# Opening of a hybrid encoder step: ones multiplied ahead of x, squares without adds on GpSimd, and a new order of statistics, keys and gates

**Profile.** How to read it: one execution, slowest core, us unless ns; L and a number is a source line. 1 busy time by engine, 2 the same in 40 slices (tenths; PEclk the granted TensorE clock), 3 DMA queues, 4 the chain that set the end, 5 groups by cost and what they waited for, 6 DMA issues and landing times.

```text
span 546.2 us, 14832 instructions; the slowest of 8 cores (542.2 to 546.2 us)
## 1 busy us (share of the span) xinstructions
PE 527.5 (97%) x5328; PEld 472.7 (87%) x5328; DVE 340.4 (62%) x637; ACT 279.6 (51%) x546; POOL 131.8 (24%) x279
## 2 busy tenths in 40 slices
PE   3999999999999999999999999999999999999995
PEld 2899999999999999999999999999987755555563
DVE  3858843887978667999999999048323311133333
ACT  5675633445446567776767766057134314334344
POOL 3100600313210122555555552012162000000001
PEclk9999999999999999999999999999999999999998
DMA  7954652022023399655555545577889988888871
GB/s 183 313 175 148 213 154 78 2 78 79 2 79 116 118 318 330 210 181 163 183 162 181 164 135 168 151 202 228 263 271 273 298 283 277 279 272 268 265 243 38
DMA packets 30905, 103.04 MB, mean 189 GB/s; under 512 B 3784, under 2 KB 6252, under 8 KB 30832
## 3 DMA queue, kind: packets, MB, share of 16 engines
q1 hardware_dynamic: 30096, 100.91, 59.0%
q0 software_dynamic: 592, 1.15, 0.8%
q10 hardware_dynamic: 144, 0.02, 0.0%
HBM read 100.17 MB, written 2.02 MB: 187 GB/s over the span
## 4 chain that ended last, share of the span: by engine, by line
PE 93%; DVE 2%; issue 1%; DMA 1%; ACT 1%; SPq 0%; DVEq 0%; ACTq 0%
PE ps L560 36%; PE ps L1469 20%; PE ps L1302 12%; PE ps L714 9%; PE ps L1240 3%; PE ps L603 2%; DMA w_raw<-in_w_tiles 1%; PE ps L755 1%; PE ps L1980 1%; PE ps L785 1%; PE ps L732 1%; DVE x_act_lo L1365 1%; PE ps L1668 1%; PE ps L786 1%; DVE w_lo L542 1%
## 5 line engine op out<-in xcount | busy, mean ns | idle before, releaser
L560 PE MATMUL ps<-x_act_hi,w_hi 128*128 128x274 f32 x488 | 142.6, 292 | 0.5 <-DVE x_act_lo L1365 0.5
L560 PE MATMUL ps<-x_act_lo,w_hi 128*128 128x274 f32 x488 | 141.8, 291 | 0.0
L560 PE MATMUL ps<-x_act_hi,w_lo 128*128 128x274 f32 x488 | 141.5, 290 | 0.0
L542 DVE TENSOR_TENSOR w_lo<-w_raw,w_hi 128x1024 fp32r<-128x1024 f32 (+1 forms) x102 | 121.6, 1214 | 5.8 <-ACT w_hi L533 5.7
L533 ACT ACTIVATE w_hi<-w_raw 128x1024 fp32r<-128x1024 f32 (+1 forms) x102 | 102.3, 1030 | 12.1 <-PE ps L560 10.7
L560 PEld LDWEIGHTS ps<-x_act_hi,w_hi 128*128 128x128 f32 x488 | 92.0, 189 | 0.8 <-issue 0.7
L560 PEld LDWEIGHTS ps<-x_act_lo,w_hi 128*128 128x128 f32 x488 | 92.5, 190 | 0.1
L560 PEld LDWEIGHTS ps<-x_act_hi,w_lo 128*128 128x128 f32 x488 | 92.1, 189 | 0.0
L1469 PE MATMUL ps<-w_raw,x_own_scaled 128*32 128x256 f32 (+1 forms) x1152 | 61.3, 362 | 0.0
L2081 DVE SCALAR_TENSOR_TENSOR conv_out<-up_cols,conv_taps,conv_out 128x82 f32<-128x82 f32 x88 | 21.0, 300 | 55.0 <-PE ps L1469 37.8
L1469 PEld LDWEIGHTS ps<-w_raw,x_own_scaled 128*32 128x32 f32 x1152 | 35.2, 110 | 21.1 <-issue 2.8
(11 more groups left out here) (317 smaller groups left out, 992.0 us busy)
## 6 DMA issues: line engine op xcount, KB each, us to landing
w_raw<-in_w_tiles SPq DMA_DIRECT2D x176, 512.0 KB, 5.5
w_raw<-in_w_tiles SPq DMA_DIRECT2D x8, 384.0 KB, 3.1
x_act<-in_x_act SPq DMA_DIRECT2D x8, 137.0 KB, 4.6
x_hist<-in_x_hist SPq DMA_DIRECT2D x8, 127.0 KB, 6.0
consts<-in_consts SPq DMA_DIRECT2D x1, 731.0 KB, 10.8
sample_state<-in_state_gla SPq DMA_DIRECT2D x1, 512.0 KB, 6.7
out_gla_p<-prompt_state_new SPq DMA_DIRECT2D x1, 512.0 KB, 2.9
out_gla_s<-sample_state_new SPq DMA_DIRECT2D x1, 512.0 KB, 3.6
```

Source lines behind the costliest of these rows:

```text
L542: v.tensor_tensor(WL[SLOT[m]][:, 0:w], WRAW[SLOT[m]][:, 0:w], f32(WH[HSLOT[m]][:, 0:w]), ALU.subtract)\
L560: mm = pe.matmul(out, w[SLOT[n] if w is WL else HSLOT[n]][:, c], x[:, k, cols], start=k == 0 and a == 0, stop=k == KT - 1 and a == 2)
```

**Old kernel.**

| what | us |
|---|---|
| median of 3 runs (lowest to highest) | 547.14 (545.56 to 581.37) |
| the profiled execution, its own time | 547.76 |
| span of its slowest core (all cores 542.2 to 546.2) | 546.2 |
| PE busy in the span | 527.5 (97%) |
| DVE, ACT, POOL busy | 340.4, 279.6, 131.8 |
| share of PE in the chain that ended last | 93% |

**Task.**

```python
def rmsnorm(x, g):
    y = xf * lax.rsqrt(jnp.mean(xf * xf, -1, keepdims=True) + EPS)
    return (y * g).astype(x.dtype)

def gla_mixer(h, s0, w_in, w_g2, b_g2, g_onorm, w_out):
    p = h @ w_in                                  # 1024 x (q 512, k 512, v 1024, r 1024, gl 16)
    q, k, v, r, gl = jnp.split(p, ...)
    log_a = jax.nn.log_sigmoid((gl @ w_g2 + b_g2)) / GLA_TAU
    ...

# per layer: h = rmsnorm(x, norm_mix); x = x + mixer(h); x = x + conv_ffn(rmsnorm(x, norm_ffn))
```

**Change tried.**

- TensorE multiplies one matrix of ones by another 20 times (128 columns each, float32, results unused) into a bank that the keys of head 1 use later, ahead of its first wait for x.
- GpSimd squares blocks 0, 1 and 7 and adds nothing; block 7 is squared only after VectorE has made all low parts of x. ScalarE squares blocks 2 to 6, now behind rounding weight tile 1. VectorE makes all seven adds, behind the low part of weight tile 1.
- The statistics product stands between the history half and the own half of the keys of head 1.
- The keys of head 2 come ahead of the gates of heads 0 and 1; the order is then gates 0 and 1, keys 3, gates 2 and 3. The unit numbers (and so the banks), and the places where weight tiles are rounded, follow that order.

```diff
--- before.py
+++ after.py
@@ -447,8 +447,9 @@
         y_sum, tap0c = sem("y_sum"), sem("tap0c")
 
 
-        POOL_SQ = 3
-        F_GL, F_ST, F_K, F_Z, F_Q, F_R = 0, 2, (1, 3, 6, 9), (4, 5, 7, 8), 10, 12
+        ACT_SQ, POOL_SQ = range(2, KT - 1), (0, 1, KT - 1)
+        WARM = 20
+        F_GL, F_ST, F_K, F_Z, F_Q, F_R = 0, 2, (1, 3, 4, 7), (5, 6, 8, 9), 10, 12
         FRONT = 15
 
 
@@ -621,6 +622,9 @@
                 wait_tile(pe, T_K)
                 return first_units(k, F_K[0], lo, (XFH, XH), False, True)
 
+            pe.wait_ge(ones_set, 1)
+            for i in range(WARM):
+                pe.matmul(PS[:, 2 * (F_K[1] % 4), 0:128], ONED[:, :], ONEH[:, :], start=True, stop=True)
             pe.wait_ge(xl0, 1)
             AHEAD = 2
             for k in range(AHEAD):
@@ -631,17 +635,21 @@
                     first_gate(k + AHEAD)
 
             mm.then_inc(front_full, 2)
-            pe.wait_ge(ones_set, 1)
-            pe.wait_ge(ss0, KT - POOL_SQ)
+
+
+            wait_tile(pe, T_K + 1)
+            fm(pe, T_K + 1, PS[:, 2 * (F_K[1] % 4), 0:HIST], XFH, XFL, ALL)
+            pe.wait_ge(ss0, KT - 1)
             for p in range(2):
                 mm = pe.matmul(PS[:, 2 * F_ST + p, 0:part_n(p)], ONED[:, :], SS[:, part(p)], start=True, stop=True)
             mm.then_inc(front_full, 1)
+            fm(pe, T_K + 1, PS[:, 2 * (F_K[1] % 4) + 1, 0:N0], XH, XL, ALL).then_inc(front_full, 1)
+
             def later_keys(h):
-                if F_K[h] >= 4:
-                    pe.wait_ge(front_free, F_K[h] - 3)
+                pe.wait_ge(front_free, F_K[h] - 3)
                 two_parts(F_K[h], T_K + h)
 
-            later_keys(1)
+            later_keys(2)
             pe.wait_ge(low_lo, 1)
             for h in range(H):
                 u = F_Z[h]
@@ -651,8 +659,8 @@
                     mm = pe.matmul(PS[:, 2 * (u % 4) + p, 0:part_n(p)], GW[:, DK * h:DK * h + DK], GLS[:, part(p)],
                                    start=True, stop=True)
                 mm.then_inc(front_full, 1)
-                if h % 2:
-                    later_keys(2 + h // 2)
+                if h == 1:
+                    later_keys(3)
             for u in range(F_Q, FRONT):
                 pe.wait_ge(front_free, u - 3)
                 for p in range(2):
@@ -806,10 +814,11 @@
                 act.activation(XH[:, k, :], X[:, k, :], ACT.Copy, scale=NW[:, c:c + 1]).then_inc(xh0, 1)
                 if k == 1:
                     round_to(act, 0)
-            for k in range(POOL_SQ, KT):
+            round_to(act, 1)
+            for k in ACT_SQ:
                 act.activation(SQ0[:, k, 0:HIST], XF[:, k, :], ACT.Square)
                 act.activation(SQ0[:, k, HIST:T], X[:, k, :], ACT.Square).then_inc(sq_a, 1)
-            round_to(act, 1)
+            round_to(act, 2)
             act.wait_ge(s_con, 32)
             act.activation(GW[:, :], G2[:, :], ACT.Copy).then_inc(g2_hi, 1)
 
@@ -822,7 +831,6 @@
             act.activation(RB[:, :], RB2[:, :], ACT.Exp, scale=-0.5).then_inc(rstd, 1)
             act.wait_ge(rstd, 1)
             act.activation(RB2[:, :], RB2[:, :], ACT.Exp, scale=-1.0).then_inc(rb2, 1)
-            round_to(act, 2)
             act.wait_ge(front_free, 1)
             act.activation(GLS[:, :], GLF[:, :], ACT.Copy).then_inc(low_hi, 1)
             round_to(act, 6)
@@ -959,17 +967,21 @@
                 if k == 1:
                     rest_to(v, 0)
 
-            for k in range(POOL_SQ, KT):
-                v.wait_ge(sq_a, k - POOL_SQ + 1)
-                if k == POOL_SQ:
-                    v.wait_ge(sq_p, 2 * POOL_SQ - 1)
+
+            rest_to(v, 1)
+            v.wait_ge(sq_p, 2)
+            v.tensor_tensor(SS[:, :], SQ0[:, 0, :], SQ0[:, 1, :], ALU.add).then_inc(ss0, 1)
+            for n, k in enumerate([*ACT_SQ[0:2], KT - 1, *ACT_SQ[2:]]):
+                if k == KT - 1:
+                    v.wait_ge(sq_p, len(POOL_SQ))
                 else:
-                    v.wait_ge(ss0, k - POOL_SQ)
-                v.tensor_tensor(SS[:, :], SS[:, :] if k > POOL_SQ else SQ0[:, 0, :], SQ0[:, k, :], ALU.add).then_inc(ss0, 1)
-            rest_to(v, 1)
+                    v.wait_ge(sq_a, k - ACT_SQ[0] + 1)
+                v.wait_ge(ss0, n + 1)
+                v.tensor_tensor(SS[:, :], SS[:, :], SQ0[:, k, :], ALU.add).then_inc(ss0, 1)
 
             v.wait_ge(g2_hi, 1)
             v.tensor_tensor(GW[32:64, :], G2[32:64, :], f32(GW[32:64, :]), ALU.subtract)
+            rest_to(v, 2)
             v.wait_ge(rstd, 1)
             for p in range(2):
                 mm = v.tensor_tensor(GLF[:, part(p)], PS[0:GROWS, 2 * F_GL + p, 0:part_n(p)], RB[0:GROWS, part(p)], ALU.mult)
@@ -988,8 +1000,8 @@
 
             v.wait_ge(low_hi, 1)
             v.tensor_tensor(GLS[64:96, :], GLF[64:96, :], f32(GLS[64:96, :]), ALU.subtract).then_inc(low_lo, 1)
-            rest_to(v, 2)
             keys(1)
+            keys(2)
             for h in range(H):
                 u = F_Z[h]
                 v.wait_ge(front_full, u + 1)
@@ -999,9 +1011,11 @@
                     mm = v.tensor_scalar(LA[:, h, part(p)], PS[:, 2 * (u % 4) + p, 0:part_n(p)], NW[:, c:c + 1], 0.0,
                                          ALU.add, ALU.min)
                 mm.then_inc(front_free, 1)
-                if h % 2:
-                    rest_to(v, T_K + 3 + h // 2)
-                    keys(2 + h // 2)
+                if h == 0:
+                    rest_to(v, T_K + 3)
+                if h == 1:
+                    rest_to(v, T_Q)
+                    keys(3)
             rest_to(v, T_Q + 1)
             rest_to(v, T_R + 1)
             v.wait_ge(z_ln, 1)
@@ -1150,13 +1164,13 @@
             pool.memset(ONEH[:, :], 1.0 / DV).then_inc(ones_set, 1)
             pool.memset(EPSC[:, 0:1], EPS)
             pool.memset(EPSC[:, 1:2], DK * EPS).then_inc(ones_set, 1)
-            for k in range(POOL_SQ):
+            for k in POOL_SQ:
                 pool.wait_ge(s_x[k], 32)
+                if k == KT - 1:
+
+                    pool.wait_ge(xl0, KT + 1)
                 pool.tensor_tensor(SQ0[:, k, 0:HIST], XF[:, k, :], XF[:, k, :], ALU.mult)
                 pool.tensor_tensor(SQ0[:, k, HIST:T], X[:, k, :], X[:, k, :], ALU.mult).then_inc(sq_p, 1)
-            for k in range(1, POOL_SQ):
-                pool.wait_ge(sq_p, POOL_SQ + k - 1)
-                pool.tensor_tensor(SQ0[:, 0, :], SQ0[:, 0, :], SQ0[:, k, :], ALU.add).then_inc(sq_p, 1)
             for h in range(H):
                 s = h % 2
                 pool.wait_ge(cum, 2 * h + 2)
```

**After the run.** New time over old: 1.0132, so slower.

| what | before | after |
|---|---|---|
| median, us (lowest to highest) | 547.5 (545.56 to 612.51) | 553.76 (551.9 to 555.93) |
| the profiled execution, its own time | 547.76 | 554.54 |
| span of its slowest core (all cores) | 546.2 (542.2 to 546.2) | 553.0 (547.7 to 553.0) |
| mean granted TensorE clock of the cores | 0.996 to 0.999 | 0.984 to 0.995 |

The change made the kernel slower: ratio 1.0132 to the kernel before (95% interval 1.0116 to 1.0148), about 7 us. In some executions, whatever the kernel, the cores of one die show a lower clock and the time is longer (581.37 and 612.51 us before), and the ratio leaves these out.

The account below looks back on a forecast made before the run. TensorE was taken as the bound (97% busy). Up to 3.7 us won in head 0, less the later sum of squares, left 0.9 to 1.6 us, less perhaps some tenths later: 546.1 us, between 543.8 and 547.9.

Parts of the forecast that it names:

- the busy times from the statistics to the first query tile: Opening: statistics 0.9, half a head 3.1, two heads at 6.1 each, gates 1.0 us; first query tile at 44.3 to 45.0 us.
- 288 products in 36.7 us: Unbroken TensorE stretch of the kernel before, from which the prediction took 6.1 us for each head.
- tiles 5 (first query unit), 7 and 11: Strongest way to slower: late gate sums delay these rounded weights beyond TensorE's need, costing more than was won, 548.3 us.
- The idle time at the statistics: After 2.9 us of the history half of head 1, TensorE idles 2 to 3 us until the sum of squares stands.
- The seven adds: VectorE's sum of squares, behind head 1's low weights: about 5.4 us, standing at 27 to 27.7 us against 24.1 before.
- The gain: Head 0's keys at the opening end near 22 us instead of 25.7, up to 3.7 us won.
- the two reasons given: For head 0: ones multiplied first make TensorE fast when data come; without GpSimd's adds VectorE keeps up. Up to 3.7 us.
- the prediction's premise: TensorE bounds the kernel nearly everywhere (97% busy), so microseconds saved ahead of its dense stretch shift the end one for one.

**Why the prediction was wrong.**

**The main cause.** The changed kernel takes 1.3% more because TensorE waits 3.1 to 3.2 us for the low part of the weights of head 3 (weight tile 3), and on six of eight cores then runs for a while at the lower clock. In the order of before, the keys of head 2 stood between gates 0 and 1 and the keys of head 3: 6.2 us of products, under which ScalarE took absolute values and VectorE read out the gates and made that low part. The change took those products away from there and put the low part behind the readout of gate 0, so that ScalarE (0.9 us from gate to usable value), VectorE's readout (0.8) and the low part (1.2) stand in the open. With this one instruction moved ahead of VectorE's readout of the keys of head 2, the kernel took 547.63 us, ratio 1.0037 instead of 1.0132; with the new order alone in the kernel before it took 551.73, ratio 1.0108. Most of the 1.32% is thus the new order, and most of that is one instruction's place.

**The step that failed.** The prediction added up the busy times from the statistics to the first query tile (statistics, half a head, two heads, gates), with no wait in between, and put the start of that tile at 44.3 to 45.0 us instead of 45.9. It started at 51.0 us on the slowest core. The term that was put at nothing is the wait for weights inside this stretch: the prediction sized the heads by 288 products in 36.7 us of the kernel before, a stretch in which the weights were always ready. It looked for late weights only behind the stretch, at tiles 5 (first query unit), 7 and 11. Tile 5 did come late, and TensorE waited 0.7 us for it; for tile 3, inside the summed stretch, it waited 3.2 us. VectorE's program in the diff shows the order (readout of keys 2, readout of gate 0, then tile 3), and from the durations of these steps in the kernel before the delay could be worked out: about 2.9 us from the end of the gate products to the low part.

**The second half of it, the clock.** The prediction had no term for what TensorE does after a wait. On the slowest core 7 products ran between 39 and 43 us; the granted clock then read 0.72 and 0.71 between 43 and 49 us, a mix of 2.4 and 1.2 GHz, and the 48 products of head 3 took 7.62 us. Over the eight cores they took 6.15 to 8.84 us, in the mean 1.6 us more than the 6.15 us at full rate; two cores lost nothing. On three cores the clock fell while TensorE was still waiting, and the 48 products took 8.7 to 8.8 us; on three it fell after products had started again, and they took 7.6 to 7.7 us. The time is that of the slowest core, so a loss on any core can set it. The Trainium skill, "TensorE: Matmul & The Clock Gate", section "What's actually happening", says that the gate is set by how busy TensorE has been recently; this trace agrees, as the fall comes behind 4 us with 7 products, on the slowest core 1.3 us after products had started again.

**The idle time at the statistics** was foreseen at 2 to 3 us and measured at 0.9 to 2.6 us. The seven adds were to end at 27 to 27.7 us and ended at 28.7 on the slowest core: they began at 22.7 us, 0.4 us past the estimate (the last low part of x was ready at 20.9 instead of 20.1), and took 6.0 instead of 5.4 us, with 1.1 us for the first one, during which GpSimd was squaring block 7. A side effect of this wait was missed: behind it the granted clock fell on two of the eight cores of the changed kernel, and on two of eight in each of the three variants that keep the new sums. On the slowest core of the kernel with the one instruction moved, the 72 products behind that wait took 10.3 instead of 9.2 us, at a granted clock of 0.76.

**The gain.** Head 0 was to end 3.7 us earlier. The last of its products starts at 22.7 us in the mean of the cores instead of 25.0, 2.3 us won. Of the two reasons given, the ones and VectorE without GpSimd's adds beside it, the first did not hold. Without the ones it starts at 22.5 us. They keep TensorE fast only until about 13.8 us on the slowest core, where the waits for x leave it idle for 2.2 of the 6 us from 8 to 14 us, and then it is slow again until 17 us; so it went on seven of the eight cores. What differs from the kernel before, with the ones and without, is that VectorE's low parts take 0.5 us each once GpSimd adds nothing, so TensorE gets its work without the 1 us break at 14.2 us and reaches the full rate at 17 instead of 20.4 us (slowest cores). That the missing adds on GpSimd are the reason is read from the traces and not shown, since they were not put back alone.

**The sum that closes.** The value tiles, the first work that is the same in all kernels, start at 75.4 to 76.7 us before and 80.5 to 84.5 after: 7.8 us later for the last core, 6.4 in the mean. Between the chains of the two slowest cores: 2.4 us won in head 0, then lost about 3.0 at the statistics, 3.2 at tile 3, 1.5 by the clock and 1.1 from there to the value tiles, with the wait at tile 5 in it, which is 6.4 lost in all; the value tiles start at 82.84 instead of 76.47 us, and the span grew by 6.8. So the prediction's premise held that time lost or won at the opening moves the end about one for one. With the instruction moved, they start at 76.5 us in the mean (before: 76.0), but spread from 74.8 to 78.5, and the slowest core sets the time. In its chain stand the wait for the sums, the lower clock after it and the short wait at tile 5; how the remaining 0.37% splits between them was not measured. With the old order instead and all else of the change kept, the kernel took 547.73 us, ratio 1.0028 (1.0014 to 1.0042): taken together, the other parts of the change cost a little as they stand, and win nothing.

**What to carry to other kernels.**

Work of TensorE that stands between a product and the next one can be what hides a chain over the other engines; before it is moved, walk the program of each other engine from the last product ahead to the operand behind, and add up its durations. A forecast that sums busy times over a stretch has to ask for every operand inside the stretch which instruction of which engine makes it and what stands ahead of that in the same queue. Count a wait of TensorE dearer than its length: here 3.2 us of waiting cost up to 2.7 us more at the lower clock.

**What the runs showed of the hardware.**

- Waits of 2.1 to 2.6 us can be enough to lose the full rate, but need not be. Of the fourteen cores with such a wait for the sums, in the changed kernel and the three variants with the same sums, eight showed a granted clock of one half from at most 1.1 us after the wait (0.51 from 27.5 to 31 us on one core) and six stayed at 1.00, among them the one that waited longest. After shorter waits for the sums no core fell.
- Of the eight waits of 3.1 us at tile 3, six were followed by slow products in the changed kernel, seven without the ones, four with the order alone.
- The start at the lower rate before the first rise does not show in the granted clock: the kernel before reads 1.00 from 16 to 20 us with 20 products in 4 us. The number of products per stretch shows it. After a first rise the column does show the fall (0.50 from 14 to 17 us in the changed kernel).
- 7 us of products of ones did not keep TensorE fast: on the slowest core 24 products filled 3.8 of the 6 us from 8 to 14 us behind them, and from 14 to 17 us the granted clock was 0.50. On the one core of eight that kept 1.00 there, 29 products filled 4.3 of these 6 us.
